# Query, scores and choice of the experts as jobs per tile and head, and where those jobs stand in the gather

## What was changed

Query, key scores and choice are split into 16 jobs, one per tile and head. `JOBS` lists them with the gather group behind whose dot products the choice stands. Job 0 (tile 0, head 0) stands ahead of the last `w_out` product on TensorE and ahead of its addition on VectorE; job 1 ahead of the first group. The other jobs stand behind single groups, tile 1's heads 2 to 7 within tile 1's own groups, and 24 of the 32 groups are now written out (16 before). The queries of tile 1's heads 0 and 1 are computed early, so that the first `peer_wq` chunk can be given up; that chunk now lies in the place of v slots, is loaded behind `w_out`, and the gathers of u no longer wait for it. In group 1 all eight gathers of u are issued first, then the eight of v of group 0. A normalisation of the weights now stands behind the dot products of the next group, ahead of their use. Banks of PSUM are given out anew.

```diff
-EARLY_PLACES = [*EARLY, CH_PEER]
+EARLY_PLACES = [*EARLY, None, CH_PEER]
...
+SUM_BANK = (0, 6)
+JOBS = [(0, 0, -1), (0, 1, -1), (0, 2, 1), (0, 3, 3), (0, 4, 5), (1, 0, 6), (0, 5, 7), (0, 6, 9), (1, 1, 10),
+        (0, 7, 11), (1, 2, 13), (1, 3, 15), (1, 4, 17), (1, 5, 19), (1, 6, 21), (1, 7, 23)]
+EARLY_QUERIES = [(1, 0), (1, 1)]
+ROLLING = [n for n, (t, h, _) in enumerate(JOBS) if (t, h) not in EARLY_QUERIES]
+ONE_BANK, LATE_QUERIES = 9, 11
+UNROLLED = 24
+
+
+def jobs_behind(g):
+
+    return [n for n, (_, _, at) in enumerate(JOBS) if at == g]
...
-        h_psum = [pair[3], pair[2]]
+        h_psum = [pair[3], pair[1]]
...
-                                sp.wait_ge(z_ready, 1)
+                                sp.wait_ge(y_psum, 1)
...
-                        if i == CH_OUT:
-                            load_chunk(CH_PEER)
...
                         if i == CH_PEER - 1:
+                            load_chunk(CH_PEER)
...
-                        pool.wait_ge(choice_ready, g + 1)
+                        pool.wait_ge(choice_ready[g // TG], g % TG + 1)
...
-                            if g == 0 and k == 4:
-
-                                pool.wait_ge(streamed, B_PEER + 2)
                             gather(u_rows, u_ring, u_landed, u_used, g, k)
-
-                            if k == GROUP - 1 and g < NG - 1:
-                                copy_indices(g + 1)
-                            if g:
+                            if g == 0 and k == GROUP - 2:
+                                copy_indices(1)
+                            if g > 1:
+                                if k == GROUP - 1 and g < NG - 1:
+                                    copy_indices(g + 1)
                                 gather(v_rows, v_ring, v_landed, v_used, g - 1, k)
+                        if g == 1:
+
+                            pool.wait_ge(q1_psum, 2)
+                            for k in range(GROUP):
+                                if k == GROUP - 1:
+                                    copy_indices(2)
+                                gather(v_rows, v_ring, v_landed, v_used, 0, k)
...
+                    def query_copy(n):
+                        r = ROLLING.index(n)
+                        act.wait_ge(q_psum, r + 1)
...
+                    query_copy(0)
+                    h_copy(0)
+                    query_copy(1)
                     act.wait_ge(x_added, 4)
                     squares(1, 1)
                     root(1, 1)
...
+                    exponentials(0)
+                    query_copy(2)
+                    hT_copies(1, 1, (0, 1))
+                    for i in range(2):
+                        act.wait_ge(q1_psum, i + 1)
+                        act.activation(peer_q[2 + i], bank[2 + i][:, 0:256].rearrange("p (i s) -> p i s", i=2),
+                                       ACT.Copy).then_inc(q1_ready, 1)
+                    exponentials(1)
...
+                    for g in range(UNROLLED):
+                        for n in jobs_behind(g + 2):
+                            if n in ROLLING:
+                                query_copy(n)
+                        experts(g, g % 2)
+                        if g == TG - 4:
                             h_copy(1)
-                        experts(2 * h + 1, 1)
-                        if h < PEER_HEADS - 3:
-                            query_copy(h + 3)
-                    with act.Fori(TG // 2, NG // 2) as i:
+                        for n in jobs_behind(g):
+                            exponentials(n)
+                    with act.Fori(UNROLLED // 2, NG // 2) as i:
...
-                    for n in range(B_OUT, B_PEER):
+
+                    def add_out(n):
...
-                    hT_copies(1, 1)
+
+                    for n in range(B_OUT, B_OUT + 3):
+                        add_out(n)
 
...
+                    def choose(n):
+
+                        t, h, _ = JOBS[n]
+                        dve.wait_ge(keys_scored, n + 1)
...
+                    def dots(g, b, t):
...
-                    choose(0, 0)
-                    normalise(1, slice(0, 1))
-                    for h in range(PEER_HEADS):
-                        if h < PEER_HEADS - 1:
-                            choose(0, h + 1)
-                        experts(2 * h, 0, 0)
-                        choose(1, h)
-                        if h == PEER_HEADS - 1:
-                            dve.sem_inc(choice_ready, TG)
-                        experts(2 * h + 1, 1, 0)
-                        if h < PEER_HEADS - 1:
-                            normalise(h + 2, slice(h + 1, h + 2))
-                        else:
-                            normalise(h + 2, slice(PEER_HEADS, 2 * PEER_HEADS))
+                    choose(0)
+                    add_out(B_OUT + 3)
+                    normalise(0)
+                    choose(1)
+                    for g in range(UNROLLED):
+                        dots(g, g % 2, g // TG)
+                        for n in jobs_behind(g - 1):
+                            if n > 0:
+                                normalise(n)
+                        weigh(g, g % 2)
+                        if g == TG:
+                            finish(0)
+                        for n in jobs_behind(g):
+                            choose(n)
+                    normalise(len(JOBS) - 1)
                     s.then(ts(layer_base[:, :], layer_base[:, :], float(N_EXPERTS), None, ALU.add))
-                    experts(TG, 0, 1)
-                    finish(0)
-                    experts(TG + 1, 1, 1)
-                    with dve.Fori(TG // 2 + 1, NG // 2) as i:
+                    with dve.Fori(UNROLLED // 2, NG // 2) as i:
...
+                    def query_products(t, h, to):
+
+                        for j in range(2):
+                            c0 = (h % 2) * 256 + j * P
+                            for k in range(KC):
+                                ins = mm(to[:, j * P:(j + 1) * P], weights(CH_PEER + h // 2, k)[:, c0:c0 + P],
+                                         hT3[:, k, t * P:(t + 1) * P], start=(k == 0), stop=(k == KC - 1))
+                        return ins
+
+                    def query(n):
+
+                        t, h, _ = JOBS[n]
+                        r = ROLLING.index(n)
+                        chunk_wait(pe, CH_PEER + h // 2)
+                        if r:
+                            pe.wait_ge(q_ready, r)
+                        if n == 3:
+                            pe.wait_ge(q1_ready, 2)
+                        elif n == LATE_QUERIES:
+
+                            pe.wait_ge(picked, ONE_BANK)
+                        query_products(t, h, query_psum(r)).then_inc(q_psum, 1)
+
+                    def key_scores(n):
+
+                        t, h, _ = JOBS[n]
+                        if n in ROLLING:
+                            pe.wait_ge(q_ready, ROLLING.index(n) + 1)
+                        else:
+                            pe.wait_ge(q1_ready, EARLY_QUERIES.index((t, h)) + 1)
+                        if n > ONE_BANK:
+                            pe.wait_ge(picked, n)
+                        elif n >= 3:
+                            pe.wait_ge(picked, n - 1)
+                        for i in range(2):
+                            ins = mm(score_psum(n)[:, i * P:(i + 1) * P], query_of(n)[:, i, :], peer_kT[:, i, :],
+                                     start=True, stop=True)
+                        ins.then_inc(keys_scored, 1)
+
+                    def first_query():
+
+                        pe.wait_ge(hT_ready, 2 * T + 2)
+                        pe.wait_ge(x_added, 3)
+                        query(0)
+                        pe.wait_ge(kT_ready, 1)
+                        key_scores(0)
...
+                            first_query()
...
+                    query(1)
+                    key_scores(1)
+                    query(2)
+
+                    pe.wait_ge(q_ready, 3)
                     transposes_h(1, 1)
                     pe.wait_ge(hT_ready, 4 * T)
+                    for i, (t, h) in enumerate(EARLY_QUERIES):
+                        query_products(t, h, bank[2 + i][:, 0:256]).then_inc(q1_psum, 1)
 
                     pe.wait_ge(picked, 1)
                     sum_from_zero(0)
+                    for g in range(UNROLLED):
+                        for n in jobs_behind(g + 2):
+                            if n in ROLLING:
+                                query(n)
+                        for n in jobs_behind(g + 1):
+                            key_scores(n)
+                        if g == TG:
+                            sum_done(0)
+
+                            pe.wait_ge(u_used, RING + GROUP * TG)
+                            sum_from_zero(1)
+                        experts(g, g // TG)
...
```

More of the change, by code:

```diff
@@ L57, in nth_reduced, with hT_bank @@
     return i + 1 if i < CH_IN else CH_IN + i - CH_MOD + 1
[L60 to L64, removed]
+def hT_bank(i, t):
+    if i == 0:
+        return 4 + 2 * t
+    return (4, 2)[t]
```

(133 more changed lines are left out.)

10 lines of the change are left out of this document (removed).

## What the kernel has to compute

```python
h2 = _rmsnorm(x, norm2_g[l]) * (1.0 + sc2) + sh2
x = x + g2 * _peer(h2, peer_wq[l], peer_k1[l], peer_k2[l], peer_u[l], peer_v[l])
...
q = (hc @ wq).reshape(PEER_CHUNK, PEER_HEADS, PEER_QDIM)
s1 = jnp.einsum('chd,nd->chn', q[..., :half], k1).astype(jnp.float32)
s2 = jnp.einsum('chd,nd->chn', q[..., half:], k2).astype(jnp.float32)
v1, i1 = lax.top_k(s1, PEER_TOPK)
v2, i2 = lax.top_k(s2, PEER_TOPK)
cand = (v1[..., :, None] + v2[..., None, :]).reshape(PEER_CHUNK, PEER_HEADS, PEER_TOPK * PEER_TOPK)
sc, ci = lax.top_k(cand, PEER_TOPK)
e = (jnp.take_along_axis(i1, ci // PEER_TOPK, axis=-1) * PEER_KEYS
     + jnp.take_along_axis(i2, ci % PEER_TOPK, axis=-1))
gw = jax.nn.softmax(sc, axis=-1)
hid = jnp.einsum('chkd,cd->chk', u[e], hc).astype(jnp.float32)
act = (jax.nn.gelu(hid, approximate=False) * gw).astype(hc.dtype)
return jnp.einsum('chk,chkd->cd', act, v[e])
```

## Where the time went without the edit

| | value |
|---|---|
| median of three runs | 2030.74 us |
| the profiled execution | 2033.49 us, its span 2031.8 us |
| granted TensorE clock, mean | 0.961 |
| busy: PE / DVE / ACT / POOL | 82% / 66% / 22% / 50% |
| gathers (software DMA queue) | 536.94 MB, 66.6% of 16 engines' span |
| other loads (hardware queue) | 108.81 MB, 15.2% |

### One profiled run, no edit

The page is one execution under the profiler, slowest core; times in us unless marked ns, Lnnn a source line. Parts: engine busy times, 40 slices in busy tenths (PEclk is TensorE's granted clock), DMA queues, the critical chain, the costliest instruction groups (busy, mean ns, idle before and its releaser), DMA issues. The chain is left out here.

```text
span 2031.8 us, 18765 instructions
## 1 busy us (share of the span) xinstructions
PE 1664.3 (82%) x5689; PEld 884.5 (44%) x5689; DVE 1335.1 (66%) x3042; ACT 447.6 (22%) x1032; POOL 1022.8 (50%) x1198
## 2 busy tenths in 40 slices
PE   5999987888987777777769998968898777777776
PEld 3887745444432222222248876454444222222222
DVE  4876656988987544444349765479899975444443
ACT  1132331222222211111111333312222221111112
POOL 3000002777777777777330000037777777777772
PEclk9988988999999999999979899989999999999998
DMA  8760216999999999999796703179999999999996
GB/s 294 283 218 23 81 47 229 401 408 408 407 399 407 409 410 410 410 410 410 298 325 232 240 1 125 42 253 410 406 406 405 405 408 409 410 410 409 410 410 256
DMA packets 210035, 646.71 MB, mean 318 GB/s; under 512 B 19014, under 2 KB 30626, under 8 KB 209954
## 3 DMA queue, kind: packets, MB, share of 16 engines
q0 software_dynamic: 147456, 536.94, 66.6%
q1 hardware_dynamic: 62500, 108.81, 15.2%
HBM read 644.63 MB, written 1.05 MB: 318 GB/s over the span
## 5 line engine op out<-in xcount | busy, mean ns | idle before, releaser
L1742 PE MATMUL pair<-scratch,nsa 128*128 128x512 f32 x2048 | 982.2, 610 | 271.9 <-DMA scratch<-in_peer_v_dram,idx_cur 230.1
L1247 DVE CUSTOM_DVE_ANT_0 scratch<-scratch,pair 128x1024 f32<-128x1024 f32 x512 | 608.5, 1219 | 335.3 <-DMA scratch<-in_peer_u_dram,idx_cur 330.9
L1742 PEld LDWEIGHTS pair<-scratch,nsa 128*128 128x128 f32 x2048 | 356.9, 190 | 888.5 <-ACT nsa L796 473.0
L523 POOL DMA_INDIRECT scratch<-in_peer_u_dram,idx_cur x512 | 488.8, 955 | 180.8 <-issue 131.2
L523 POOL DMA_INDIRECT scratch<-in_peer_v_dram,idx_cur x512 | 482.5, 942 | 167.6 <-issue 121.4
L796 ACT ACTIVATE nsa<-ident,act_w 128x128 f32<-128x128 f32 x512 | 204.7, 401 | 919.1 <-PE pair L1742 891.3
L533 POOL COPY idx_cur<-idx_all 128x8 int32<-128x8 int32 x64 | 13.1, 205 | 608.5 <-DVEq L1228 608.3
L1349 PE MATMUL pair<-hT,wring 128*128 128x256 f32 x640 | 144.1, 388 | 2.2 <-DMA wring<-in_w_in_dram 2.2
L1349 PEld LDWEIGHTS pair<-hT,wring 128*128 128x128 f32 x640 | 124.6, 195 | 21.1 <-DMA wring<-in_w_in_dram 2.6
L1691 PE MATMUL pair<-wring,mixT 128*128 128x512 f32 x128 | 56.3, 595 | 5.4 <-DVE mixT L1144 3.7
L1487 PE MATMUL pair<-scratch 128*128 128x128 f32 x448 | 56.8, 285 | 0.3 <-DVE scratch L1054 0.3
(11 more groups left out here) (320 smaller groups left out, 1553.3 us busy)
## 6 DMA issues: line engine op xcount, KB each, us to landing
wring<-in_ada_w_dram SPq DMA_DIRECT2D x24, 1024.0 KB, 7.5
scratch<-in_ada_w_dram SPq DMA_DIRECT2D x24, 1024.0 KB, 11.7
wring<-in_w_in_dram SPq DMA_DIRECT2D x20, 1024.0 KB, 7.3
wring<-in_w_out_dram SPq DMA_DIRECT2D x8, 1024.0 KB, 13.9
wring<-in_peer_wq_dram SPq DMA_DIRECT2D x8, 1024.0 KB, 6.8
scratch<-in_peer_u_dram,idx_cur POOLq DMA_INDIRECT x512, 9.0
scratch<-in_peer_v_dram,idx_cur POOLq DMA_INDIRECT x512, 9.6
scratch<-in_peer_wq_dram SPq DMA_DIRECT2D x4, 1024.0 KB, 6.4
```

Source lines behind the costliest of these rows:

```text
L523: pool.indirect_dma_start(ring[:, k, :], None, table, bass.IndirectOffsetOnAxis(ap=idx_cur[:, at:at + 1], axis=0))\
L1247: dve.tensor_tensor_reduce(out=row, in0=row, in1=h_psum[t][:, :], scale=1.0, scalar=0.0, op0=ALU.mult, op1=ALU.add, accum_out=hid[:, b * G ...
L1742: ins = mm(bank[2 * t + c][:, :], diag[k % 2], v_ring[:, k, c * 512:(c + 1) * 512], start=False, stop=False, skip_group_check=True)
```

## Measured

The kernel now needs 3.2% more time.

The kernel became slower: 2096.44 us median of four runs, against 2030.49 us for the kernel before in the same session. The ratio is 1.0315, 95% interval 1.029 to 1.034. The profiled spans are 2098.2 and 2031.8 us.

A forecast was written before the change was run, and what follows sets the result against it. The prediction took DMA to bound the gather of expert rows, so only each layer's gather start could move: 8 us earlier, twice, 16 us in all, giving 2014.5 us, range 2009 to 2023.

The forecast's parts named there:

- what the earlier start is worth: Start of each layer's gather: first choice, first dots and next u gathers about 8 us earlier, 16 us over two layers.
- what fills the hole: Gap in gather issue early in each layer: stays (6.87 us), but the last two peer_wq chunks, 4 MB, can fill it.
- the step that the rest of the gather keeps the DMA's pace: Gather of expert rows, 410 to 990 us: DMA-bound at 408 GB/s, so spreading choices over 24 groups gives almost nothing.
- The way named for the other side: Groups 3 to 11: waits add 3 us to each of seven, DMA starves about 18 us a layer, about 2050 us; slower 0.06.

## Afterwards

### Why the prediction was wrong

**The cause.** The changed kernel took 2096.4 us where the kernel before took 2030.5, because ScalarE's copy of a query out of PSUM was placed ahead of the Gelu of a group. The copy waits for TensorE's query product, which stands behind the expert products of the group before; so the Gelu, VectorE's weighing, the next choice and the next dots all waited, the ring of u slots filled, and the gather, which sets the pace, stopped. With the copies put behind the Gelu and nothing else changed the kernel took 2035.4 us (ratio 1.0012 to the kernel before; 1.0315 without the move), and from 400 to 800 us the DMA moved 409 GB/s instead of 379. With five copies a layer of the old kernel put ahead of its Gelu, and nothing else changed, that kernel went from 2032.6 to 2122.1 us. The Trainium skill, page "PSUM — Partial Sum Buffer", section "Engine vs sequencer instructions", says that the queues of ScalarE, VectorE and GpSimd are strict FIFO; the trace agrees: in one group the Gelu had its input at 459.3 us and ran at 465.32, right behind a copy that ended its wait of 8.29 us at 465.04.

**A second, smaller hold.** Behind the last choice VectorE asked at once for its exponentials, which ScalarE comes to only behind the eight diagonals of that group: 10.98 us of standing, of which 5.9 us were lost in layer 1. With that normalisation of the weights put behind the next dots, and nothing else changed, the ratio went from 1.0315 to 1.0252; on top of the moved copies, the same move took it from 1.0012 to 0.9927. Some 5 us of the latter stood ahead of the gather of layer 1 in the profiled executions, where both kernels run the same code; the gathers of the two layers give 13.5 us.

**Right: what the earlier start is worth.** The forecast was that the first choice, and all behind it, would come some 8 us earlier in each layer, because it no longer waits for the last `w_out` product and tile 1's norm, and that the `peer_wq` chunks would fill the hole in the issue of gathers. Counted from the first three `w_out` products, the changed kernel began the first choice of layer 1 9.3 us earlier and the first Gelu 8.7 us earlier (8.9 us in layer 2). With both holds taken out the kernel took 2016.2 us, 0.73% or 14.8 us by the ratio below the kernel before. The traces add up to the same: 8.7 and 8.9 us won at the start, 1.6 and 1.7 us lost again before the last Gelu of each layer, 14.3 us. The forecast had 16 us; it left out the small loss behind the start.

**Partly right: what fills the hole.** The hole stayed, 6.64 us where 6.87 us was forecast, and the DMA share from 337 to 347 us was 0.97. But the `peer_wq` chunks had landed by then (0.04 MB against 3.30 MB of gathers). They shared the DMA engines with the first u gathers from 320 to 337 us, and gathers that this delayed landed in the hole.

**Wrong: the step that the rest of the gather keeps the DMA's pace.** The forecast reasoned that DMA binds the stage (408 GB/s) and VectorE is busy for 383 of 580 us, so that spreading the choices would change almost nothing there. The changed kernel's DMA moved 379 GB/s from 400 to 800 us, where the kernel before moved 407. What the forecast added up is volume. It holds for the volume: with the moves made, the same jobs ran at 409 GB/s from 400 to 800 us. It says nothing of order. The ring of 8 slots lets VectorE pause for a limited time only: in one group, 6.35 us of waiting and 9.6 us of choice made 16.3 us without a dot and stopped the gathers for 5.66 us. Without the wait the same pause is 10 to 11 us, and the DMA stayed at its pace. The copies sat in exactly the groups that have a choice behind them, in which most of that slack was already in use.

**The way named for the other side** was the right one in kind (waits among query, copy, scores and choice). It was given 3 us for each of seven groups, about 18 us a layer, and slower a chance of 0.06. Layer 1 lost 44.6 us behind its first Gelu. Groups 1 to 22 lost 28.8 us, 2.9 us for each of the ten copies there, so the size of one hold was right and their number too small. Group 1, with an eleventh copy, lost 9.9 us, and the hold at the end of the choices 5.9; the forecast named neither. What should have been read from the diff is one line: in ScalarE's list of the kernel before, the copy stood behind the eight diagonals of a group, with the query product long done (one product ended at 385.4 us, its copy ran at 396.09). In the new list it stands ahead of the group's Gelu, while TensorE's query still stands between the expert products of the group before and those of the same group.

**Left open.** Two things were not run alone. In group 1 the eight v gathers of group 0 now come in one burst behind the u gathers, so TensorE's first expert product waited to 356.1 us, and ScalarE and VectorE behind it. With both moves made VectorE still stands 12.74 us there for its Gelu, where the longest such wait of the kernel before was 1.6 us, and the step from the first Gelu to the second takes 22.5 us against 19.6. By group 3 most of it is made up: 61.2 us against 60.5 in layer 1. So of the 9.9 us that group 1 lost in the changed kernel, some 7 us went with the copies, and that the burst makes the other 2.9 is read from the trace, not shown by a run. The second is TensorE's clock, which was lower while the holds stood (see the last section); how much of the loss went through it no run separates.

### What to carry to other kernels

Before moving a wait in the list of an engine, write down for that wait who fulfils it and what stands ahead of that work in the other engine's list, and then which work behind the wait does not need it: a copy out of PSUM belongs behind everything short that a busy partner waits for. A stage bound by DMA through a ring of slots keeps its pace only while each pause of the engine that frees the slots is shorter than the ring's slack (here pauses of 10 to 13 us between dots were hidden and pauses of 16 us were not), so add up the longest pause, not the mean busy share. And an engine should not ask for a result in the same breath in which it hands over the input, when the partner has a group's worth of work ahead of it.

### What the runs showed of the hardware

The granted clock of TensorE followed the holds: from 400 to 800 us its mean was 0.94 of full speed in the changed kernel and 0.95 in the old one with its copies ahead, against 1.00 in the kernel before and in the one with the copies moved back. TensorE's single waits had become longer: in that stretch of the changed kernel it waited 24 times for ScalarE's diagonals, 52.0 us in all and up to 4.2 us at once, against 7.1 us in all and at most 0.6 us in the kernel before. Over the whole execution its expert products took 632 ns in the mean instead of 610. The lower clock went away with the order of the copies, while all the products stayed, so it followed from the holds; whether it made them longer is not shown.
